# Two layer norms of a two-block transformer kernel: three 256-column matmuls into one accumulator, and the mean subtracted by TensorE

## What was changed

In the projections `rg_out` and `do` all eight chunks use `three`. The mean's matmul is made with a matrix of -1/512 in place of ones, so that PSUM holds minus the mean; the matrix overwrites the constant `rot`, which is not used any more by then. TensorE adds minus the mean to the accumulators of the chunks 5, 6 and 7 with one more matmul each, over the same sum of four outputs. VectorE makes each output in one operation, and subtracts the mean from the outputs 0 to 4 straight from PSUM. GpSimd's later sums get a buffer of their own, since the sum of four stays in use. The four other layer norms are as before, but for that buffer.

```diff
+        rest_sum = scr[:, 1792:2048]
+        minus_mean = con[:, CCOL["rot"]:CCOL["rot"] + P]
...
-                    if src is acts and m < m_n - 1:
+                    if src is acts and m < m_n - 1 and not shift:
                         return halves(b, hi, lo, act_both[:, first_k + k], start, stop)
...
-                                mm = step(k + j, b, w_hi[:, u.slot(), w], w_lo[:, u.slot(), w], kq, kq == 0, kq == kc - 1)
+                                mm = step(k + j, b, w_hi[:, u.slot(), w], w_lo[:, u.slot(), w], kq, kq == 0,
+                                          kq == kc - 1 and not (shift and k + j > FIRST_MEAN))
+                            if shift and k + j > FIRST_MEAN:
+                                mm = nc.tensor.matmul(pt[:, b, 0:S], *shift, start=False, stop=True)
...
-                        nc.tensor.matmul(pt[:, 4, 0:S], ones, mean_sum, start=True, stop=True).then_inc(mean_ready, 1)
-                project(name, kc, acts, wait_src, each=each, first_k=first_k, follows=kc > 8)
+                        nc.tensor.matmul(pt[:, 4, 0:S], minus_mean if kc <= RC else ones, mean_sum, start=True, stop=True
+                                         ).then_inc(mean_ready, 1)
+                project(name, kc, acts, wait_src, each=each, first_k=first_k, follows=kc > 8,
+                        shift=(minus_mean, mean_sum) if kc <= RC else None)
...
-                column_sums(6, mean_sum, True)
+                column_sums(6, rest_sum, True)
...
+            def into_y_centred(n):
+
+                def go(m):
+                    b = m.base
+                    if b == 0:
+                        dve.wait_ge(ln_out, DC * n)
+                    v.scalar_tensor_tensor(out=y[:, b, :], in0=x[:, b, :], scalar=ALPHA, in1=pt[:, b % 4, 0:S],
+                                           op0=ALU.mult, op1=ALU.add).then_inc(acc_free, 1)
+                    if b == FIRST_MEAN:
+                        dve.wait_ge(mean_ready, n + 1)
+                        dve.wait_ge(acc_free, LN_ACC[n] + b + 1)
+                        for k in range(b + 1):
+                            v.tensor_tensor(y[:, k, :], y[:, k, :], pt[:, 4, 0:S], ALU.add).then_inc(centred, 1)
+                return go
...
+            v.memset(minus_mean, -1.0 / (FIRST_MEAN * P))
...
-            units("rg_out", before=into_y(1), hold=True)
+            units("rg_out", before=into_y_centred(1), hold=True)
...
-            units("do", before=into_y(4), hold=True)
+            units("do", before=into_y_centred(4), hold=True)
...
-                        g_.tensor_tensor(mean_sum, y[:, 4, :] if k == 4 else mean_sum, y[:, k + 1, :], ALU.add
+                        g_.tensor_tensor(rest_sum, y[:, 4, :] if k == 4 else rest_sum, y[:, k + 1, :], ALU.add
```

More of the change, by code:

```diff
@@ L444, in project @@
             def project(name, kc, src, wait_src=None, after=None, each=None, first_k=0, pending=0,
-                        follows=False, wide=2, whole=False):
+                        follows=False, wide=2, whole=False, shift=None):
                 u0, m0, m_n = UNIT0[name], ACC0[name], CHUNKS[name]
```

## What the kernel has to compute

```python
def layer_norm(x, g, b):
    mu = jnp.mean(x, axis=-1, keepdims=True)
    xc = x - mu
    var = jnp.mean(xc * xc, axis=-1, keepdims=True)
    return xc * lax.rsqrt(var + LN_EPS) * g + b

# second_block, for each layer
x = layer_norm(ALPHA * x + 0.5 * swiglu(x, w_in0, w_out0), g0, b0)
mix = rglru_block(x, ...) if layer == 0 else dilated_attention(x, k, v, w_q, w_o)
x = layer_norm(ALPHA * x + mix, g1, b1)      # mix ends in "@ w_out" (rg_out: 1280 x 1024, do: 1024 x 1024)
x = layer_norm(ALPHA * x + 0.5 * swiglu(x, w_in1, w_out1), g2, b2)
```

## Baseline

| | before |
|---|---|
| time, median of 3 | 2006.27 us (2004.07 to 2007.76) |
| profiled execution, its time | 2007.73 us |
| its span | 2005.9 us |
| PE (TensorE matmul) busy | 1905.3 us, 95% |
| DVE (VectorE) busy | 1351.4 us, 67% |
| ACT (ScalarE) busy | 1150.4 us, 57% |
| POOL (GpSimd) busy | 515.3 us, 26% |
| chain that ended last | PE 80%, DVE 8%, issue 5%, POOL 4%, ACT 2% |

### Profiler output for the unedited kernel

One profiled execution on the slowest core, in us unless ns is written; L12 is line 12 of the kernel. 1 busy time (PEld: TensorE's weight loads), 2 busy tenths in 40 slices (PEclk: granted clock), 3 DMA queues, 4 the chain that ended last, 5 costly groups with the idle time before them and its releaser, 6 DMA issues.

```text
span 2005.9 us, 32782 instructions
## 1 busy us (share of the span) xinstructions
PE 1905.3 (95%) x11142; PEld 1646.7 (82%) x11142; DVE 1351.4 (67%) x1972; ACT 1150.4 (57%) x1853; POOL 515.3 (26%) x523
## 2 busy tenths in 40 slices
PE   7989999999899999999998889999999999879998
PEld 6756988889659878888888878888888888668887
DVE  5746676785477776766667877666566666966665
ACT  4444654544256554568746748844588454648853
POOL 1121164441023362411212131112011120631112
PEclk9988999999899999999999989999999999989999
DMA  6402446566425366665653536663666555025662
GB/s 229 151 32 67 134 149 188 188 187 197 119 66 168 105 189 181 190 187 186 212 168 117 186 98 192 185 216 116 203 183 200 184 159 178 1 74 160 186 215 79
DMA packets 86764, 312.10 MB, mean 156 GB/s; under 512 B 10368, under 2 KB 15616, under 8 KB 86400
## 3 DMA queue, kind: packets, MB, share of 16 engines
q1 hardware_dynamic: 86368, 309.01, 49.8%
q10 hardware_dynamic: 288, 1.64, 0.2%
HBM read 309.56 MB, written 1.05 MB: 155 GB/s over the span
## 4 chain that ended last, share of the span: by engine, by line
PE 80%; DVE 8%; issue 5%; POOL 4%; ACT 2%; DMA 0%; POOLq 0%; ACTq 0%; SPq 0%; DVEq 0%
PE pt L441 36%; PE pt L442 18%; PE pt L435 5%; PE pt L436 5%; PE pt L437 5%; PE pt L528 1%; DVE w_lo L1479 1%; PE pt L532 1%; PE pt L530 1%; POOL scr L2082 1%; POOL y L2046 1%; DVE scr L1660 1%; PE pt L663 1%; POOL act_both L2084 1%; PE pt L653 1%
## 5 line engine op out<-in xcount | busy, mean ns | idle before, releaser
L1479 DVE TENSOR_TENSOR w_lo<-raw,w_hi 128x1024 fp32r<-128x1024 f32 (+2 forms) x548 | 711.0, 1299 | 296.2 <-ACT w_hi L998 289.1
L998 ACT ACTIVATE w_hi<-raw 128x1024 fp32r<-128x1024 f32 (+2 forms) x548 | 598.6, 1095 | 418.9 <-PE pt L442 251.1
L441 PE MATMUL pt<-in_both,w_hi 128*128 128x512 f32 x2112 | 752.0, 401 | 6.7 <-issue 6.6
L442 PE MATMUL pt<-in_both,w_lo 128*128 128x256 f32 x2112 | 594.9, 282 | 0.0
L441 PE MATMUL pt<-act_both,w_hi 128*128 128x512 f32 x1414 | 505.0, 401 | 14.5 <-POOL act_both L2084 6.4
L441 PEld LDWEIGHTS pt<-in_both,w_hi 128*128 128x128 f32 x2112 | 399.4, 189 | 107.0 <-issue 7.8
L442 PEld LDWEIGHTS pt<-in_both,w_lo 128*128 128x128 f32 x2112 | 401.5, 190 | 0.1
L442 PE MATMUL pt<-act_both,w_lo 128*128 128x256 f32 x1414 | 397.4, 281 | 0.0
L441 PEld LDWEIGHTS pt<-act_both,w_hi 128*128 128x128 f32 x1414 | 268.1, 190 | 82.4 <-POOL act_both L2084 7.6
L442 PEld LDWEIGHTS pt<-act_both,w_lo 128*128 128x128 f32 x1414 | 269.4, 191 | 0.2
L2098 POOL TENSOR_TENSOR act_both<-scr,act_both 128x256 f32 x88 | 100.2, 1138 | 502.3 <-ACT act_both L1367 502.3
(11 more groups left out here) (248 smaller groups left out, 2464.8 us busy)
## 6 DMA issues: line engine op xcount, KB each, us to landing
raw<-in_fi SPq DMA_DIRECT2D x176, 512.0 KB, 3.7
raw<-in_ff SPq DMA_DIRECT2D x128, 512.0 KB, 3.7
raw<-in_fo SPq DMA_DIRECT2D x64, 704.0 KB, 4.2
raw<-in_dq SPq DMA_DIRECT2D x24, 512.0 KB, 4.3
raw<-in_mq SPq DMA_DIRECT2D x16, 512.0 KB, 3.7
raw<-in_mo SPq DMA_DIRECT2D x16, 512.0 KB, 4.2
raw<-in_rg_u SPq DMA_DIRECT2D x10, 512.0 KB, 3.6
raw<-in_rg_y SPq DMA_DIRECT2D x10, 512.0 KB, 3.9
```

The lines of the kernel that those rows point to most:

```text
L441: nc.tensor.matmul(pt[:, b, :], lhs_hi, both.rearrange("p t s -> p (t s)"), start=start, stop=False)
L442: return nc.tensor.matmul(pt[:, b, 0:S], lhs_lo, both[:, 0, :], start=False, stop=stop)
L998: nc.scalar.activation(w_hi[:, u.slot(), w], raw[:, u.slot(), w], ACT.Copy).then_inc(hi_split, 1)
L1479: v.tensor_tensor(w_lo[:, u.slot(), w], raw[:, u.slot(), w], w_hi[:, u.slot(), w].bitcast(F32), ALU.subtract).then_inc(lo_split, 1)
```

## Forecast, written ahead of the run

Both stages were taken as bound by TensorE until the chunks are done, then by a VectorE and GpSimd tail; 2.9 us won behind do and perhaps 0.1 lost behind rg_out gave 2.8 us off, 2003.3 us, range 2000.0 to 2006.0.

## Measured

The kernel needs nearly the same time, 0.39% less.

The changed kernel takes 1999.07 us (median of 8 runs), the kernel before 2007.01 us (8 runs): ratio 0.9961, 95% interval 0.9948 to 0.9974, so 5 to 10 us off. Most of the chance (0.65) had been given to a change of at most 0.2%; it measured 0.4%.

A forecast was written before the change was run, and what follows sets the result against it.

The forecast's parts named there:

- The pace of TensorE: Chunks of rg_out and do: the third matmul costs about 0.006 us per step, 0.8 us over 126 steps.
- The added matmuls: Three fp32 matmuls of 256 columns in each of the two norms: 0.53 us each, 1.6 us per norm.
- a way to a slower kernel: Added fp32 matmuls drain TensorE, 1.5 us instead of 0.5, six times; tail keeps GpSimd waits: about 2010 us; slower 0.08.
- The wait ahead of the column sums: Before the column sums: nothing won, perhaps 0.1 us lost behind rg_out; 2.9 us won behind do.
- The step that failed: Sum closed at the column sums: 2.8 us off, plus some tenths if they run without the pause before them.

## Review

### Why the prediction was right in direction and a good half of the gain was missing

**The main cause.** In the kernel before, TensorE paused 1.74 us behind rg_out and 3.76 us behind do, waiting for sums that VectorE and GpSimd made late. Its granted clock was 1.00 ahead of the pauses, fell to 0.50 (from 2.4 to 1.2 GHz) 0.98 and 0.58 us after the column sums had begun, and stayed there through the broadcasts and the first matmuls of the next projection. The change removes nearly all of the pause, and the clock falls later or not at all. Behind rg_out it stayed at 1.00 all through; from the first column sum to the 96th matmul of the next projection TensorE took 23.00 us in place of 26.52. Behind do it fell only 3.41 us after the first column sum, and the stretch took 25.15 us in place of 28.08. That is 6.4 us of the 9.8 us that the two stages won: 3.5 us in the column sums and broadcasts, 2.0 us in the first 96 matmuls, and 0.9 us in one instruction of VectorE between them, whose shortening is not explained.

Two runs show that the pause, and not the work of VectorE and GpSimd, made the difference. With the kernel before otherwise untouched, 13 and 29 matmuls of no use that filled the pauses brought it to 1999.76 us (ratio 0.996), and won 6.4 us in the same stretches. With TensorE held back about as long in the changed kernel (1.82 and 3.66 us) it took 2007.16 us (ratio 1.0005), 8.1 us more than without; in its trace the hold itself is 5.4 us, and the slower tails and first matmuls 7.3 us, more together than the times show.

The Trainium skill, in TensorE: Matmul & The Clock Gate, section What's actually happening, says that TensorE's clock is gated, that being throttled is the default and activity releases it. The traces agree: the clock was 1.00 ahead of the two pauses and 0.50 from 1 us into the column sums behind them on.

**The pace of TensorE: right.** The prediction said that a step of three 256-column matmuls costs hardly more than the pair of 512 and 256 columns. In the kernel before the pair took 0.35 us and the three 0.36 us, and in the changed kernel the three take 0.36 us. A weight load is shown there with 0.19 us, and it starts 0.12 us ahead of its own matmul, together with the matmul before (1187.01 and 1187.13 us behind rg_out), so the loads cost no time of their own. The Trainium skill, in TensorE: Matmul & The Clock Gate, section Step-by-step: what each phase is for, says that the next tile's weights load while this tile's matmul runs; the trace agrees.

**The added matmuls: mis-sized, in the safe direction.** 0.53 us each was forecast, read from the mean's own matmul in do, which ran behind a wait of 0.94 us; inside the stream they take 0.43 us. The prediction had also named a way to a slower kernel, that each of them drains TensorE and costs 1.5 us. That did not occur: from the mean to the end of the last matmul TensorE took 1.3 us more behind either projection, where three of 0.53 us would have made 1.6.

**The wait ahead of the column sums: right in the main.** Forecast were nothing or 0.1 us lost behind rg_out and 2.9 us won behind do, 2.8 us in all. From the start of the projections to the first column sum the traces show 0.55 and 2.84 us won, 3.4 us in all. Behind rg_out the end of TensorE's chunks moved back by 1.35 us and not by the 2.0 us forecast. VectorE waits for TensorE ahead of each of the last three outputs (0.82, 1.40 and 1.63 us behind rg_out), where it had been behind.

**The step that failed.** The prediction let the sum end at the column sums and gave the rest only "some tenths if the column sums run without the pause before them". It put no price on TensorE's clock behind the pause. That term measured 6.4 us: 2.38 and 2.04 us up to the first matmul of the next projection, 1.14 and 0.89 us in its first 96. The sign of it stood in the trace of before, in the timeline of PE behind rg_out:

```profile
1185.68 0.58 PE L864 MATMUL pt<-con,scr 128*128 128x1 f32 x4
1186.12 0.94 PE L864 MATMUL pt<-con,y 128*128 128x1 f32 x4
1186.92 0.99 PE L864 MATMUL pt<-con,spare 128*128 128x1 f32 x4
1187.78 3.34 PE L871 MATMUL pt<-con,tiny 128*128 128x128 f32 x12
```

The first four column sums took 0.47 us (1185.21 to 1185.68) and the last four 0.86 us (1186.92 to 1187.78), and the granted clock from there to the next projection was 0.50. I read the pause as a wait that could be taken away, and did not look at the clock behind it.

**Which part did it.** With the subtraction on TensorE alone (and so no sums prepared ahead) the kernel took 1999.27 us, ratio 0.9964; with the three matmuls alone 2003.92 us, ratio 0.9985, since pauses of 1.10 and 3.24 us remained and the clock still fell. The intervals are too wide to tell 0.9964 from the whole change. By the traces the whole change is 2.4 us better in the two stages (9.84 against 7.43): 0.5 us lie ahead of the mean in do, where a wait of 0.76 us stayed, and 2.1 us in the tails and the first matmuls behind them, where the clock fell later or not at all.

**What stays open.** The pause explains when the clock fell, but it does not alone decide whether it falls. The six traces have twelve such tails. In the six with a pause of 1.10 us or more ahead of the column sums the clock fell 0.05 to 1.96 us after the first of them. In the six with under 0.5 us it stayed up in two, both behind rg_out, and in four it fell, 2.50 to 5.42 us after the first column sum; one of these four had no pause ahead at all. The tail has pauses of its own (in the changed kernel behind do 0.47 us and, ahead of the next projection, about 2 us), and no run filled those. There is one trace of each kernel, so how much of the difference from trace to trace is chance isn't known. The clock of the other executions is on record only as a mean over the whole run, and it goes the same way: its median is 0.966 in 27 runs of the kernel before, 0.9675 in 10 with the three matmuls alone, 0.968 in 10 with TensorE held, 0.970 in 8 of the changed kernel, 0.9705 in 10 with the subtraction alone and 0.972 in 6 with the pauses filled. As an estimate, 0.004 of 2007 us is 8 us, what the difference between before and changed would be worth if TensorE's clock paced all of it; the times differ by 7.9 us.

### What to carry to other kernels

Price a pause of TensorE at its length plus what follows it at the lower clock: read the granted clock of the stretch behind the pause before the sum is closed, above all where a chain of small matmuls and then a new projection follow. The cheap test is to fill the pause with matmuls whose results nobody reads; if that alone gains and the granted clock rises with it, the clock is the cause, and taking work off the engine that TensorE waits for can be worth more than the wait it removes. Where TensorE paces the kernel and VectorE lags, a few more matmuls of 0.4 us on TensorE can be a better bargain than 3 us on VectorE.

### What the runs showed of the hardware that was not expected

- A pause as short as 1.10 us ahead of the column sums was followed by a granted clock of 0.70 in the stretch behind them and 7.44 us of tail, against 5.90 us with no pause.
- With no pause ahead of the column sums the clock could still fall within the tail: with the subtraction on TensorE alone it fell behind rg_out 5.42 us after the first of them.
- Filling a pause with 13 and 29 useless matmuls (1.72 and 3.64 us of TensorE) made the whole kernel about 7 us faster.
- Code that is the same in all six kernels reached the start of rg_out between 1140.7 and 1148.2 us, so a difference of two spans says little about a change of this size, and stretches between the same two matmuls say much more.
